# Gathering and scattering the tokens of 32 experts: index column from a copy and two row buffers, in place of a direct index column and four row buffers

## The chip, the cores and the metric

The kernel runs on one core of one Trainium2 chip. Its engines are TensorE (PE), VectorE (DVE), ScalarE (ACT), GpSimd (POOL) and SyncE (SP), which issues most of the DMAs. The metric is the device time of one execution in microseconds. Lower is better.

## The reference

One decoder layer over 512 tokens of width 1024: a mixing part (dilated attention, a convolution branch, an mLSTM and their gated merge), then a mixture of experts, then a per-layer embedding and a last RMSNorm. The change touches only the mixture of experts. Each token chooses one of four groups and, in it, two of eight experts:

```python
lg = (hf @ w_rg) + b_rg                        # 4 groups, top 1
le = ((hf @ w_re) + b_re).reshape(t, 4, 8)     # 8 experts of the group, top 2
wts = p_g[:, None] * softmax(top_v)
eid = g_sel[:, None] * 8 + top_i
# for every expert e, over the tokens that chose it:
hb = silu(xb @ w_gate[e]) * (xb @ w_up[e])     # 1024 -> 256
y  = (hb @ w_down[e]) * w[:, None]             # 256 -> 1024
# out[token] += y, for its two experts
```

So 1024 rows (512 tokens, two experts each) are spread over 32 experts. All numbers are float32.

## The kernel before

Everything ahead of the experts (projections, attention, convolution, mLSTM, merge, router) takes the first 780 us of the trace or so, and the change leaves it as it is. The router ends in a table in HBM with 64 places for each expert: which token stands in a place, in which row of `expert_rows` its result goes, and its weight. GpSimd writes the table with eight indirect DMAs (L1569). SP loads it back as the tile `table` [128, 48, 4], in which the column n belongs to expert n. A token's row of 1024 numbers is handled as two halves of 512, so that the 64 places of an expert fill 128 partitions: partition p < 64 holds the first half of the token in place p, and partition p + 64 the second.

Then come 32 expert steps. In step n:

- SP loads the weights of expert n (`we`, 24 KB on each of 128 partitions) into one of four slots. The load for expert n + 4 is issued when `down(n)` has read the slot (`down_done`).
- GpSimd gathers the token rows of an expert from `normed` in HBM into `xr` (line 1582, `gather_rows`), by an indirect DMA that takes one index for each partition. At the step's end it scatters `yr` to `expert_rows` in HBM (line 1588, `scatter_rows`).
- TensorE runs `up(n)` (16 matmuls, two passes each, so 32 in the trace), then `turn_block(n + 1)`: it waits for the gather of block n + 1 and transposes it (L1024). Then come `turn_hidden(n)` (L1040), for which it waits for the swish of VectorE, and `down(n)` (four matmuls, 8 in the trace). In the trace `down(n)` and `up(n + 1)` stand as one piece of 40 matmuls on L755.
- ScalarE computes a sigmoid for the swish (L700), copies the transposed hidden block (L705), and scales the result by the token's weight into `yr` (L712, `scale_rows`, semaphore `y_scaled`).
- VectorE computes the swish (L1474, L1476) and spreads the transposed block into `xT` (L1467).

The tiles `xr` and `yr` have four buffers each, all in `mT` (`ROWS = 4`). GpSimd first issues four gathers. Then, for each n, it waits until block n is transposed (`rows_turned`), issues the gather of block n + 4 into the buffer that has come free, waits for `y_scaled` n + 1 and issues the scatter of block n. The offsets of both DMAs are read straight from a column of `table`: the loop over the 32 experts is written out, so the column's address is a constant. ScalarE's loop is written out as well, and `scale_rows(n)` waits for the scatter of block n - 4, from the fifth block on. TensorE, VectorE and SP have loops of four steps each.

Both indirect DMAs go through the DMA queue of GpSimd (q0, software_dynamic in the profile), and all of SP's DMAs through q1. The page gives the share of both as one of the same 16 DMA engines.

When a step is over, the last scatter must have landed. Then GpSimd sets `ov_all` (the memset of L1621), SP loads the rows of `expert_rows`, and the embedding part and the last norm follow.

Of the kernel before, what the change touches and what calls it, by code (L numbers as in the profile page):

```python
# [35 lines left out]
P = 128  # L36
D = 1024
SEQ = 512
# [26 lines left out]
ROWS = 4  # L65
# [56 lines left out]
def build(nc, x, consts, chan, if_bias, r_bias, g_final, w_cm, w_tm, w_if, w_gate, w_branch, w_out,  # L122
# [5 lines left out]
    with ExitStack() as ctx:  # L128
# [131 lines left out]
        xr = [mflat[:, b * 512:(b + 1) * 512] for b in range(ROWS)]  # L260
        yr = [mflat[:, (ROWS + b) * 512:(ROWS + b + 1) * 512] for b in range(ROWS)]
# [139 lines left out]
        blank_stored = sem("blank_stored")  # L401
        rows_gathered = [sem(f"rows_gathered{b}") for b in range(ROWS)]
# [10 lines left out]
        rows_scattered = [sem(f"rows_scattered{b}") for b in range(ROWS)]  # L413
# [22 lines left out]

        SCATTERED = NEXP // ROWS * 16

# [103 lines left out]
        def _(act):  # L542
# [164 lines left out]
            def scale_rows(n, b2, slot, scattered):  # L707

                act.wait_ge(down_done, n + 1)
                if scattered is not None:  # L710
                    act.wait_ge(rows_scattered[slot], scattered)
                act.activation(yr[slot], Y[b2][:, :], ACT.Copy, scale=table_w(n)).then_inc(y_scaled, 1)  # L712
# [4 lines left out]
            for n in range(NEXP):  # L717
                gate_sigmoid(n, n % 2)
                hidden_copy(n, n % 2)
                scale_rows(n, n % 2, n % ROWS, n // ROWS * 16 if n >= ROWS else None)  # L720
            for b in range(ROWS):
                act.wait_ge(rows_scattered[b], SCATTERED)
            with act.If(n_over > 0):
                with act.Fori(0, MAX_OVER) as j:
                    with act.If(j < n_over):
                        gate_sigmoid(NEXP + j, 0)
                        hidden_copy(NEXP + j, 0)
                        scale_rows(NEXP + j, 0, 0, SCATTERED + j * 16)

# [23 lines left out]
        def _(pe):  # L753
# [264 lines left out]
            def turn_block(n, slot, gathered, value, first=False):  # L1018

                pe.wait_ge(gathered, value)  # L1020
                if not first:
                    pe.wait_ge(xT_ready, n)
                for k in range(KD // 2):
                    last = pe.transpose(TR[:, k * P:(k + 1) * P], xr[slot][:, k * P:(k + 1) * P], ident)  # L1024
                last.then_inc(rows_turned, 1)
# [34 lines left out]
            def expert_step(n, i, b, gu_unused=False, last_one=False):  # L1060
                b2 = b % 2
# [460 lines left out]
        def _(pool):  # L1522
            pool.memset(blank[:, :, :], 2 * OUT_OF_RANGE).then_inc(ready, 1)
            pool.wait_ge(ready, 1)
            for half in range(2):
                slots = slice(half * BLK // 2, (half + 1) * BLK // 2)
                pool.dma_start(table_dram.rearrange("(j b) w -> j b w", b=NBLK)[slots], blank[slots, :, :])\
                    .then_inc(blank_stored, 16)
            pool.wait_ge(blank_stored, 32)
# [36 lines left out]
            pool.memset(mflat[:, 0:ROWS * 512], 0.0).then_inc(ready, 1)  # L1566
# [19 lines left out]
            def scatter_rows(slot, row_halves, done):  # L1586

                pool.indirect_dma_start(out=expert_halves,  # L1588
                                        out_offset=bass.IndirectOffsetOnAxis(ap=row_halves, axis=0),
                                        in_=yr[slot], in_offset=None, bounds_check=4 * SEQ - 1,  # L1590
                                        oob_is_err=False).then_inc(done, 16)
# [12 lines left out]
            for b in range(ROWS):  # L1604
                pool.wait_ge(rows_scattered[b], SCATTERED)
            with pool.If(n_over > 0):
                with pool.Fori(0, MAX_OVER) as j:
                    with pool.If(j < n_over):
                        take_wait(0)
                        pool.tensor_copy(gidx[:, 0:1, :], table[:, bass.ds(NEXP + j, 1), 0:2]).then_inc(idx_copied, 1)  # L1610
                        pool.wait_ge(idx_copied, 2 * j + 1)
                        take_wait(1)
                        gather_rows(0, gidx[:, 0, 0:1], ov_gathered)
                        pool.wait_ge(y_scaled, NEXP + 1 + j)
                        take_wait(0)
                        pool.tensor_copy(sidx[:, 0:1, :], table[:, bass.ds(NEXP + j, 1), 0:2]).then_inc(idx_copied, 1)
                        pool.wait_ge(idx_copied, 2 * j + 2)
                        take_wait(1)
                        scatter_rows(0, sidx[:, 0, 1:2], rows_scattered[0])
# [71 lines left out]
```

## Time and profile before

| | us |
|---|---|
| median of 3 runs | 1153.51 (1152.51 to 1155.96) |
| the profiled execution | 1152.51 |
| its span, from the first instruction to the last | 1150.7 |
| TensorE busy (matmul) | 1006.4 (87%) |
| VectorE busy | 435.5 (38%) |
| ScalarE busy | 288.0 (25%) |
| GpSimd busy | 174.3 (15%) |
| mean granted TensorE clock | 0.931 of full speed |

A DMA issue on GpSimd is counted as busy only for the time in which the descriptors are written. The transfer itself stands nowhere as a row of its own. Its end is seen where an instruction waits for it: "[2.48 <-DMA mT<-normed,table]" says that the engine was idle for 2.48 us, until a gather had landed. In the chain of work that ended last, a DMA's piece lasts from its issue to the instruction that it let go. The granted clock is given as a share of full speed: 1.00 is 2.4 GHz, and the other level is half of it, 1.2 GHz. TensorE is the busiest engine over the whole span, which says little on the expert steps; they have to be read by themselves.

### The profile page before, as it was taken

Reading aid. Unit: us, or ns where it says so; the run is one execution under the profiler, and the core shown is the slowest. Engines: PE = TensorE matmul, PEld = TensorE weight load, DVE = VectorE, ACT = ScalarE, POOL = GpSimd, SP = SyncE. Lnnn points to the kernel's source line nnn. Section 1 sums busy time; section 2 is a strip of 40 time slices with the busy share of each in tenths; the row PEclk is TensorE's granted clock in tenths of the full one; section 3 lists DMA queues with packets and bytes.
Section 4 is the critical chain, followed back from the end, with each engine's and each line's share of the span. In section 5 each row is a group of like instructions: output and inputs, shape, how many; then the busy total and the mean of one; then the engine's idle time right before and its main releaser. Section 6 shows DMA issues by size and latency. Waiting matters only on the chain.

```text
span 1150.7 us, 12392 instructions
## 1 busy us (share of the span) xinstructions
PE 1006.4 (87%) x4516; PEld 667.0 (58%) x4516; DVE 435.5 (38%) x952; ACT 288.0 (25%) x474; POOL 174.3 (15%) x184
## 2 busy tenths in 40 slices
PE   6789999989999997999999999975888778888596
PEld 6568677867767784666666664472444344444242
DVE  5496449338643933542222211232111111111443
ACT  3322432533343234321111100111111111111333
POOL 0131330340133022000000000003222222221000
PEclk9989899989989995999999999957899989998798
DMA  5211032004102001252222216071699999997400
GB/s 206 91 55 56 1 110 86 6 1 146 55 0 93 34 27 55 83 228 83 83 82 82 82 39 272 36 292 11 247 424 427 429 426 397 405 428 311 169 37 36
DMA packets 29072, 176.37 MB, mean 153 GB/s; under 512 B 11836, under 2 KB 12220, under 8 KB 22768
## 3 DMA queue, kind: packets, MB, share of 16 engines
q1 hardware_dynamic: 23600, 167.41, 36.9%
q0 software_dynamic: 5440, 8.54, 2.0%
q8 instruction: 19, 0.31, 0.1%
q14 instruction: 13, 0.11, 0.0%
HBM read 171.59 MB, written 12.71 MB: 160 GB/s over the span
## 4 chain that ended last, share of the span: by engine, by line
PE 63%; DMA 12%; DVE 10%; issue 9%; ACT 3%; POOL 1%; DVEq 0%; SPq 0%; POOLq 0%; ACTq 0%
PE bank L755 61%; DMA mT<-normed,table 10%; DVE arena L1233 2%; DVE low_parts L1166 2%; DVE arena L1273 1%; DMA arena<-in_w_branch 1%; PE bank L975 1%; PE bank L847 1%; DVE hT_parts L1161 1%; DMA x_sb<-in_x 0%; PE bank L783 0%; PE bank L1040 0%; ACT yT L705 0%; DMA table<-table_dram 0%; ACT mT L712 0%
## 5 line engine op out<-in xcount | busy, mean ns | idle before, releaser
L755 PE MATMUL bank<-arena 128*128 128x64 f32 (+7 forms) x624 | 186.7, 451 | 23.1 <-DVE arena L1257 8.9
L755 PE MATMUL bank<-arena,yT 128*64 128x256 f32 (+1 forms) x1280 | 185.0, 446 | 12.7 <-ACT yT L705 11.7
L755 PE MATMUL bank<-mT_parts,low_parts 128*128 128x512 f32 x448 | 178.8, 399 | 0.0
L755 PEld LDWEIGHTS bank<-arena 128*128 128x128 f32 (+1 forms) x624 | 108.5, 215 | 97.5 <-issue 70.2
L755 PE MATMUL bank<-mT_parts,x_parts 128*128 128x512 f32 x320 | 139.5, 436 | 17.4 <-DVE low_parts L1166 13.6
L755 PEld LDWEIGHTS bank<-arena,yT 128*64 128x64 f32 x1280 | 93.0, 143 | 96.7 <-issue 46.8
L755 PE MATMUL bank<-hT_parts,x_parts 128*128 128x512 f32 x320 | 129.6, 405 | 0.0
L1166 DVE TENSOR_TENSOR low_parts<-arena,x_parts 128x1024 fp32r<-128x1024 f32 (+1 forms) x44 | 62.3, 1415 | 149.8 <-ACT x_parts L569 118.4
L755 PEld LDWEIGHTS bank<-mT_parts,low_parts 128*128 128x128 f32 x448 | 85.8, 192 | 20.3
L755 PE MATMUL bank<-yT,arena 128*128 128x512 f32 x192 | 86.3, 592 | 0.0
L755 PEld LDWEIGHTS bank<-mT_parts,x_parts 128*128 128x128 f32 x320 | 61.8, 193 | 39.8 <-issue 18.8
L1474 DVE TENSOR_TENSOR yT<-bank,yT 128x128 f32<-128x128 f32 x32 | 9.3, 292 | 195.7 <-ACT yT L700 172.5
L1233 DVE SCALAR_TENSOR_TENSOR arena<-arena,chn 128x512 f32<-128x512 f32 x116 | 80.4, 758 | 0.0
L755 PEld LDWEIGHTS bank<-hT_parts,x_parts 128*128 128x128 f32 x320 | 61.9, 194 | 19.0 <-issue 5.7
L755 PE MATMUL bank<-arena,hT 128*128 128x512 f32 (+1 forms) x192 | 71.9, 528 | 0.8 <-DVE hT L1125 0.8
L1273 DVE CUSTOM_DVE_ANT_0 arena<-bank,arena 128x128 f32<-128x128 f32 (+3 forms) x96 | 38.7, 453 | 72.4 <-issue 60.0
L1588 POOL DMA_INDIRECT expert_rows<-mT,table x32 | 32.1, 1002 | 189.9 <-ACT mT L712 189.9
L755 PEld LDWEIGHTS bank<-yT,arena 128*128 128x128 f32 x192 | 36.3, 189 | 37.1 <-issue 35.0
L755 PEld LDWEIGHTS bank<-arena,hT 128*128 128x128 f32 x192 | 39.0, 243 | 31.5 <-issue 30.3
L755 PE MATMUL bank<-mT_parts,cm_high_b 128*128 128x512 f32 x128 | 50.8, 397 | 3.2 <-DVE low_parts L1166 3.2
L1024 PE MATMUL bank<-cst,mT 128*128 128x128 f32 x128 | 22.8, 305 | 34.0 <-DMA mT<-normed,table 34.0
L667 ACT ACTIVATE arena<-bank 128x512 f32<-128x512 f32 x24 | 14.3, 595 | 145.5 <-PE bank L755 145.5
(224 smaller groups left out, 1154.8 us busy)
## 6 DMA issues: line engine op xcount, KB each, us to landing
arena<-in_w_expert SPq DMA_DIRECT2D x32, 3072.0 KB
arena<-in_w_cm SPq DMA_DIRECT2D x32, 512.0 KB, 3.6
arena<-in_w_gate SPq DMA_DIRECT2D x8, 1536.0 KB, 6.5
arena<-in_w_tm SPq DMA_DIRECT2D x4, 1536.0 KB, 6.7
arena<-in_w_branch SPq DMA_DIRECT2D x8, 768.0 KB, 8.0
x_sb<-in_x SPq DMA_DIRECT2D x8, 512.0 KB, 5.6
arena<-in_w_out SPq DMA_DIRECT2D x1, 4096.0 KB, 12.1
arena<-in_w_pg SPq DMA_DIRECT2D x2, 2048.0 KB
```

The source lines that it names most:

```text
L667: act.activation(sgm[:, br], (PA, S_1, S_16)[br][:, :], ACT.Sigmoid).then_inc(gate_read, 1)
L755: return pe.matmul(out, lhsT, rhs, start=start, stop=stop)
L847: last = pe.transpose(TR[:, j * P:(j + 1) * P], psm[:, u % 2, j * P:(j + 1) * P], ident)
L975: last = pe.transpose((S_16, OUT)[half][:, k * P:(k + 1) * P], x_sb[:, t, (4 * half + k) * P:(4 * half + k + 1) * P], ident)
L1024: last = pe.transpose(TR[:, k * P:(k + 1) * P], xr[slot][:, k * P:(k + 1) * P], ident)
L1161: dve.tensor_tensor(h_low[:, k, :], hT[:, k, :], h_high[:, k, :].bitcast(F32), ALU.subtract).then_inc(h_split[0], 1)
L1166: dve.tensor_tensor(low, weights, high.bitcast(F32), ALU.subtract).then_inc(done, 1)
L1233: dve.scalar_tensor_tensor(cacc[:, j % 2], ypad[:, j:j + SEQ], w31(j), cacc[:, j % 2], ALU.mult, ALU.add).then_inc(conv_step, 1)
L1273: dve.tensor_tensor_reduce(out=sc[:, u % 2, at:at + width], in0=bank[:, 0:width], in1=bias[:, s, b0:b0 + width], scale=1.0, scalar=-3e38, ...
L1474: dve.tensor_tensor(sgx[b2], GU[b2][:, 0:P], sgx[b2], ALU.mult).then_inc(gate_mul, 1)
L1588: pool.indirect_dma_start(out=expert_halves, out_offset=bass.IndirectOffsetOnAxis(ap=row_halves, axis=0), in_=yr[slot], in_offset=None, bo ...
```

## The change

The tiles `xr` and `yr` have two buffers each. GpSimd and ScalarE run the expert steps in a loop of four. Because the column of `table` is then chosen by a register, GpSimd first copies the column into a small tile (`gidx` for the gather, `sidx` for the scatter), waits for its own copy, and the indirect DMA reads its indices there. `take_wait` is a one-element addition that takes up a wait. Two gathers are issued ahead of the loop, and in it the gather of block n + 2 where that of block n + 4 was. ScalarE's `scale_rows(n)` waits for the scatter of block n - 2. The clearing of the row buffers (L1566) covers 1024 columns in place of 2048. The path for experts with more than 64 tokens is rewritten to the same pattern.

```diff
-        xr = [mflat[:, b * 512:(b + 1) * 512] for b in range(ROWS)]
-        yr = [mflat[:, (ROWS + b) * 512:(ROWS + b + 1) * 512] for b in range(ROWS)]
+        xr = [mflat[:, b * 512:(b + 1) * 512] for b in range(2)]
+        yr = [mflat[:, (2 + b) * 512:(3 + b) * 512] for b in range(2)]
...
             n_over = act.value_load(ctl[0:1, 0:1], min_val=0, max_val=MAX_OVER)
-            for n in range(NEXP):
-                gate_sigmoid(n, n % 2)
-                hidden_copy(n, n % 2)
-                scale_rows(n, n % 2, n % ROWS, n // ROWS * 16 if n >= ROWS else None)
+            with act.Fori(0, NEXP // RING) as i:
+                for b in range(RING):
+                    gate_sigmoid(RING * i + b, b % 2)
+                    hidden_copy(RING * i + b, b % 2)
+                    scale_rows(RING * i + b, b % 2, (1 + 2 * i + b // 2) * 16)
...
                 if not last_one:
-                    turn_block(n + 1, (b + 1) % ROWS, rows_gathered[(b + 1) % ROWS], (i + (b + 1) // ROWS + 1) * 16)
+                    turn_block(n + 1, other, rows_gathered[other], (2 * i + (b + 1) // 2 + 1) * 16)
...
-            pool.memset(mflat[:, 0:ROWS * 512], 0.0).then_inc(ready, 1)
+            pool.memset(mflat[:, 0:D], 0.0).then_inc(ready, 1)
...
-            def gather_rows(slot, token_halves, done):
-
-                pool.indirect_dma_start(out=xr[slot], out_offset=None, in_=normed_halves,
-                                        in_offset=bass.IndirectOffsetOnAxis(ap=token_halves, axis=0),
+            def gather(b2, col, done, count):
+
+                take_wait(0)
+                pool.tensor_copy(gidx[:, b2:b2 + 1, :], table[:, bass.ds(col, 1), 0:2]).then_inc(idx_copied, 1)
+                pool.wait_ge(idx_copied, count + 1)
+                take_wait(1)
+                pool.indirect_dma_start(out=xr[b2], out_offset=None, in_=normed_halves,
+                                        in_offset=bass.IndirectOffsetOnAxis(ap=gidx[:, b2, 0:1], axis=0),
                                         bounds_check=2 * SEQ - 1, oob_is_err=False).then_inc(done, 16)
...
-            for n in range(ROWS):
-                gather_rows(n, table[:, n, 0:1], rows_gathered[n])
+            gather(0, 0, rows_gathered[0], 0)
+            gather(1, 1, rows_gathered[1], 1)
...
-            for n in range(NEXP):
-                slot = n % ROWS
-                if n + ROWS < NEXP:
+            def serve(n, b2, gathers, scattered):
+
+                if gathers is not None:
                     pool.wait_ge(rows_turned, n + 1)
-                    gather_rows(slot, table[:, n + ROWS, 0:1], rows_gathered[slot])
+                    pool.wait_ge(rows_gathered[b2], gathers)
+                    gather(b2, n + 2, rows_gathered[b2], 2 + 2 * n)
                 pool.wait_ge(y_scaled, n + 1)
-                scatter_rows(slot, table[:, n, 1:2], rows_scattered[slot])
-            for b in range(ROWS):
+                pool.wait_ge(rows_scattered[b2], scattered)
+                scatter(b2, n, rows_scattered[b2], NEXP + n if gathers is None else 3 + 2 * n)
+
+            with pool.Fori(0, NEXP // RING - 1) as i:
+                for b in range(RING):
+                    serve(RING * i + b, b % 2, (2 * i + b // 2 + 1) * 16, (1 + 2 * i + b // 2) * 16)
+            for n in range(NEXP - RING, NEXP):
+                serve(n, n % 2, (n // 2 + 1) * 16 if n + 2 < NEXP else None, (1 + n // 2) * 16)
```

`scatter` is written like `gather`, with `sidx` and its second column. On GpSimd, at the start of the expert steps, this stood in a row before (the names in the brackets are the semaphores that an instruction waits for; the last two rows repeat for each expert):

```order
L1582 DMA mT<-normed,table 128x512 [waits ready,n2_stored,table_loaded]
L1582 DMA mT<-normed,table 128x512 x3
L1596 TENSOR_LOAD ctl [waits routed]
L1596 ISA x2
L1582 DMA mT<-normed,table 128x512 [waits rows_turned]
L1588 DMA expert_rows<-mT,table 2048x512 [waits y_scaled]
```

And this is what stands there now, for one expert inside the loop (an ISA row is a register or wait instruction; the number of a line is that of the changed file):

```order
L1607 ISA [waits rows_turned]
L1577 TENSOR_TENSOR takes_wait<-cst 1x1 [waits rows_gathered0]
L1582 ISA
L1582 COPY gidx<-table 128x2
L1583 ISA
L1577 TENSOR_TENSOR takes_wait<-cst 1x1 [waits idx_copied]
L1585 DMA mT<-normed,gidx 128x512
L1577 TENSOR_TENSOR takes_wait<-cst 1x1 [waits rows_scattered0,y_scaled]
L1591 ISA
L1591 COPY sidx<-table 128x2
L1592 REGISTER_ALU
L1577 TENSOR_TENSOR takes_wait<-cst 1x1 [waits idx_copied]
```

The scatter's DMA (L1594) follows. Each of the two DMAs now has three small instructions ahead of it on GpSimd, and the gather in this place belongs to the block two experts ahead, not four.

## Rows read from the trace of the kernel before

**Rows 1.** The page: DMA busy in tenths and GB/s, in 40 slices of 28.8 us

```profile
DMA  5211032004102001252222216071699999997400
GB/s 206 91 55 56 1 110 86 6 1 146 55 0 93 34 27 55 83 228 83 83 82 82 82 39 272 36 292 11 247 424 427 429 426 397 405 428 311 169 37 36
```

**Rows 2.** The chain that ended last, 780 to 1075 us: start us, us, what

```profile
802.45 3.34 DMA mT<-normed,table
...
883.81 27.78 DMA mT<-normed,table
...
956.30 27.15 DMA mT<-normed,table
...
1012.60 24.17 DMA mT<-normed,table
...
1065.71 2.72 DMA expert_rows<-mT,table
```

**Rows 3.** One step in order of time: start us, us, engine, line, what [idle before]

```profile
863.01 0.66 PE L1024 MATMUL bank<-cst,mT 128*128 128x128 f32 x4
...
864.80 5.39 PE L755 MATMUL bank<-arena,yT 128*64 128x512 f32 x40 [0.37 <-ACT yT L705]
...
866.78 0.69 ACT L712 ACTIVATE mT<-bank,table 128x512 f32<-128x512 f32 x1 [2.04 <-PE bank L755]
...
868.27 1.00 POOL L1588 DMA_INDIRECT expert_rows<-mT,table  x1 [4.78 <-ACT mT L712]
869.58 1.03 POOL L1582 DMA_INDIRECT mT<-normed,table  x1 [0.30 <-issue]
...
870.12 0.66 PE L1024 MATMUL bank<-cst,mT 128*128 128x128 f32 x4
```

**Rows 4.** TensorE in order of time, 885 to 1066 us

```profile
884.78 0.66 PE L1024 MATMUL bank<-cst,mT 128*128 128x128 f32 x4 [0.36 <-DMA mT<-normed,table]
...
974.51 0.66 PE L1024 MATMUL bank<-cst,mT 128*128 128x128 f32 x4 [1.85 <-DMA mT<-normed,table]
...
983.50 0.66 PE L1024 MATMUL bank<-cst,mT 128*128 128x128 f32 x4 [2.47 <-DMA mT<-normed,table]
...
984.63 7.08 PE L755 MATMUL bank<-arena,yT 128*64 128x512 f32 x40 [0.37 <-ACT yT L705]
991.64 0.66 PE L1024 MATMUL bank<-cst,mT 128*128 128x128 f32 x4
...
1053.36 0.66 PE L1024 MATMUL bank<-cst,mT 128*128 128x128 f32 x4
```

**Rows 5.** GpSimd in order of time, 700 to 1150 us

```profile
818.45 1.01 POOL L1588 DMA_INDIRECT expert_rows<-mT,table  x1 [9.68 <-ACT mT L712]
...
1032.64 1.00 POOL L1588 DMA_INDIRECT expert_rows<-mT,table  x1 [4.78 <-ACT mT L712]
1043.72 0.99 POOL L1588 DMA_INDIRECT expert_rows<-mT,table  x1 [10.08 <-ACT mT L712]
...
1065.71 0.97 POOL L1588 DMA_INDIRECT expert_rows<-mT,table  x1 [6.14 <-ACT mT L712]
```

**Rows 6.** Stretches: length, busy us of PE, PEld, DVE, ACT, POOL; granted clock, DMA share, GB/s

```profile
818.00:897.00 79.00, 68.85 (x494) 36.42 (x491) 13.18 (x33) 13.57 (x33) 22.37 (x22) 1.00 1.01 422
...
940.00:1004.00 64.00, 51.50 (x339) 26.55 (x341) 8.92 (x22) 9.38 (x22) 14.22 (x14) 0.92 0.99 404
```

**Rows 7.** GpSimd's groups by line and shape: count, busy us, mean ns, idle before

```profile
L1541 POOL TENSOR_TENSOR takes_wait<-cst 1x1 f32<-1x1 f32 x4 | 1.6, 401 | 0.3
L1539 POOL COPY slope_now<-cst 128x6 f32 x4 | 1.3, 328 | 24.6 <-DVE ecol L1203 23.6 <-ACT arena L638 1.1
```

**Rows 8.** The DMA queues (packets, MB, share) and issues (count, KB each)

```profile
q0 software_dynamic: 5440, 8.54, 2.0%
...
arena<-in_w_expert SPq DMA_DIRECT2D x32, 3072.0 KB
```

More of the change, by code:

```diff
@@ L64 @@
 RING = 4
-ROWS = 4
 Q0, K0, V0, CONV0, MQ0, MK0, MV0, MO0, IF0, GATE0 = (
@@ L400, in build @@
         idx_copied = sem("idx_copied")
-        blank_stored = sem("blank_stored")
-        rows_gathered = [sem(f"rows_gathered{b}") for b in range(ROWS)]
+        rows_gathered = [sem("rows_gathered0"), sem("rows_gathered1")]
         rows_turned = sem("rows_turned")
@@ L412, in build @@
         y_scaled = sem("y_scaled")
-        rows_scattered = [sem(f"rows_scattered{b}") for b in range(ROWS)]
+        rows_scattered = [sem("rows_scattered0"), sem("rows_scattered1")]
         ov_w = sem("ov_w")
@@ L435, in build @@
         TM_AFTER, TM_TILE_AT = 4, 10
-        SCATTERED = NEXP // ROWS * 16
+        SCATTERED = (1 + NEXP // 2) * 16
         CM_ORDER = 8
@@ L1015, in _, with turn_block @@
                 ple(t)
-            def turn_block(n, slot, gathered, value, first=False):
+            def turn_block(n, b2, gathered, value, first=False):
                 pe.wait_ge(gathered, value)
@@ L1023, in turn_block @@
                 for k in range(KD // 2):
-                    last = pe.transpose(TR[:, k * P:(k + 1) * P], xr[slot][:, k * P:(k + 1) * P], ident)
+                    last = pe.transpose(TR[:, k * P:(k + 1) * P], xr[b2][:, k * P:(k + 1) * P], ident)
                 last.then_inc(rows_turned, 1)
@@ L1527, in _ @@
                 pool.dma_start(table_dram.rearrange("(j b) w -> j b w", b=NBLK)[slots], blank[slots, :, :])\
-                    .then_inc(blank_stored, 16)
-            pool.wait_ge(blank_stored, 32)
+                    .then_inc(rows_scattered[half], 16)
+            for half in range(2):
+                pool.wait_ge(rows_scattered[half], 16)
             pool.wait_ge(if_projected, T)
@@ L1588, in scatter_rows, with scatter @@
+            def scatter(b2, col, done, count):
+                take_wait(0)
+                pool.tensor_copy(sidx[:, b2:b2 + 1, :], table[:, bass.ds(col, 1), 0:2]).then_inc(idx_copied, 1)
+                pool.wait_ge(idx_copied, count + 1)
+                take_wait(1)
                 pool.indirect_dma_start(out=expert_halves,
-                                        out_offset=bass.IndirectOffsetOnAxis(ap=row_halves, axis=0),
-                                        in_=yr[slot], in_offset=None, bounds_check=4 * SEQ - 1,
+                                        out_offset=bass.IndirectOffsetOnAxis(ap=sidx[:, b2, 1:2], axis=0),
+                                        in_=yr[b2], in_offset=None, bounds_check=4 * SEQ - 1,
@@ L1605, in _ @@
+            with pool.Fori(0, NEXP // RING - 1) as i:
[3 more added lines that the diff above has]
+                serve(n, n % 2, (n // 2 + 1) * 16 if n + 2 < NEXP else None, (1 + n // 2) * 16)
+            for b in range(2):
+                pool.wait_ge(rows_gathered[b], NEXP // 2 * 16)
                 pool.wait_ge(rows_scattered[b], SCATTERED)
+            pool.wait_ge(rows_turned, NEXP)
@@ L1608, in _ @@
                     with pool.If(j < n_over):
[L1609 to L1613, printed above, removed]
-                        pool.wait_ge(y_scaled, NEXP + 1 + j)
[L1615 to L1619, printed above, removed]
+                        pool.wait_ge(rows_turned, NEXP + j)
+                        gather(0, NEXP + j, ov_gathered, 2 * NEXP + 2 * j)
+                        pool.wait_ge(y_scaled, NEXP + 1 + j)
+                        scatter(0, NEXP + j, rows_scattered[0], 1 + 2 * NEXP + 2 * j)
                         pool.wait_ge(rows_scattered[0], SCATTERED + (j + 1) * 16)
```

14 lines of the change are left out of this document (6 added, 8 removed).

## The prediction

> **What bounds the kernel now.** I read the page's slices first. From the slice at 690 us on, the DMA engines are busy wherever expert weights load, and from 806 to 1036 us the row DMA shows nines, with 397 to 431 GB/s [rows 1]. The expert steps are the only part that the change touches, so TensorE's 87% over the span says nothing here. What counts is one step, then what a step takes when something is late.
>
> One step without a wait is seen between two transposes of gathered blocks: 870.12 - 863.01 = 7.1 us [rows 3]. TensorE has matmuls in nearly all of it. That is the engine's own pace.
>
> The DMA engines have a slower one. A step moves 3072 KB = 3.15 MB of weights, and q0 adds 8.54 MB / 32 = 0.27 MB of gathered and scattered rows [rows 8], together 3.41 MB. From 818 to 897 us the engines were busy all the time (share 1.01) and moved 422 GB/s [rows 6]. 3.41 MB / 422 GB/s = 8.1 us a step. So TensorE's 7.1 us can only be kept on credit: weights and gathers that are ahead. The whole loop says the same: 32 scatters start from 818.45 to 1065.71 us [rows 5], 31 steps in 247.3 us, 8.0 us each.
>
> Next the chain of waits, for what is late when the credit is gone. It is not the weights. The chain's long pieces are gathers: 27.78, 27.15 and 24.17 us from issue to the transpose that waited, against 3.34 us for the first gather, when no weights load [rows 2]. A gather of 0.13 MB thus stands in q0 behind others, and each gets through slowly while weight packets occupy the same engines. The pace of that queue can be read: from 884.78 to 983.50 us the transposes that wait for gathers follow one another in 11 steps, 8.97 us a step [rows 4]. Each step puts one gather and one scatter in the queue, so a transfer takes 4.5 us there. The piece of 27.78 us is then 6 transfers: the gather itself and the five that were still ahead of it. The kernel with four buffers has this depth. It runs 11 steps at 7.1 us while the queue fills, then at the queue's pace, until the weights have caught up and the queue empties. Over the 20 steps from 884.78 to 1053.36 us [rows 4], which hold both, a step took 8.43 us.
>
> The trace agrees in this with the Trainium skill (DMA: Bandwidth & Descriptors, section Queues, rings and completion order), by which an engine takes turns between the queues, packet by packet, so that a small transfer pays by its packets and not by its bytes. By the bytes alone the gather would need 0.13 MB / 422 GB/s = 0.3 us. The numbers below use the rows only.
>
> **The change part by part.** *The index copies.* Each DMA on GpSimd gets two one-element additions and a copy ahead of it. The nearest rows are 401 and 328 ns [rows 7]: 2 x 0.40 + 0.33 = 1.13 us, with the small gaps 1.2 us. Bounds: 0.8 us (a copy of two columns in place of six, and one of the additions done while the engine would wait) and 2 us (each register instruction and the semaphore of the copy cost like the 0.30 us ahead of an issue, [rows 3]). On the path they stand twice: ahead of the first gather, for which everything waits (+1.2), and ahead of the last scatter, which must land before the rows are loaded back (+1.2; the scatter's 2.72 us of [rows 2] stay).
>
> *When a gather starts.* Let T(n) be the start of the transpose of block n. The result of block n - 1 is scaled at T(n) + 4.5 (866.78 + 0.69 - 863.01, [rows 3]). The scatter starts 0.8 us later, the gather 1.3 us after it (868.27, 869.58), so at T(n) + 6.6. It is the gather of block n + 4, wanted at T(n) + 4 x 7.1 = T(n) + 28.4, and has 22 us. Now there are two copies ahead of it, so it starts at T(n) + 9.0, and it is that of block n + 2, wanted at T(n) + 2 x 7.1 = T(n) + 14.2. That leaves 5.2 us. With the unloaded 3.34 us it would be in time. Behind weights it isn't: its own 4.5 us plus what is left of its scatter's 4.5, issued 2.5 us earlier, is at least 6.5 us.
>
> *What a step then takes.* Let P be the step. (a) The DMA engines' work gives P of at least 8.0 to 8.1. (b) The queue's pace with weights always pending gives 8.97. (c) The two-step round of block n to block n + 2 is 2P = 9.0 + wait: with 6.5 us it gives 7.8, with scatter, gather and the full 3.34 us in a row (12.3) it gives 10.7. Above 8.1 the weights aren't always pending: load n + 4 starts only when down(n) is done, so at P = 8.6 there is a gap of some 0.5 us in each step, in which the queue gets through at its unloaded pace. That pulls P from 8.97 down towards 8.1. The nearest row with both effects is the 8.43 us of the kernel before, which still has twice the depth. I take P = 8.6, between it and 8.97, and keep 8.0 and 10.7 as ends.
>
> *The clock.* At P = 8.6 TensorE waits 1.5 us more in each step. After a wait of 1.85 us the matmuls ran at full clock, after one of 2.47 us the next 40 took 7.08 us in place of 5.39 [rows 4], which is the half clock for a part of them. So the forecast stays just under it; each wait that goes over costs 1.7 us or more, part of which the queue uses to catch up.
>
> *At no cost.* The smaller memset lies behind router work. The scatter's and ScalarE's new wait for the scatter of two blocks before: that scatter is ahead of a gather in the queue that TensorE has already used. Behind ScalarE's wait would stand the next sigmoid, and if the scatter were late by 1 us, each step would take up to 1 us more. ScalarE's loop jump comes after the scaling, where it is idle for 2 us or more anyway; GpSimd uses 2 x (1.2 + 1.3) = 5 us of a step.
>
> **The sum.** The execution took 1152.5 us, span 1150.7 and 1.8 around it. First gather +1.2. From scatter 0 to scatter 27 before: 1032.64 - 818.45 = 214.2 us [rows 5]. After: gathers 0 to 2 find an empty queue, so 2 steps of 7.1, then 25 of 8.6, 229.2 us: +15.0. From scatter 27 to 31 before: 33.1 us, with one step of 11.1 [rows 5]. After, one of 8.6, one of 7.8 and two near 7.1, since the last weights are in: 30.7 us, -2.4. Last scatter +1.2. Together +15.0, 1167.5 us. This execution lies 1.0 us below the median of 1153.5, so I say 1168. One tenth of a microsecond in P is 2.5 us.
>
> **The rivals.**
> *A, hidden.* The weights set the pace and the gathers arrive with them: P = 8.0. Then 214.2 us are as before, the tail and the two copies cancel: 1152.5, or 1155 if the tail gains nothing. For it speaks that the DMA engines are full either way; against it that in 11 steps the gather was late and not the weights. The Trainium skill has a rule that leads here (DMA: Bandwidth & Descriptors, Anatomy of one DMA, its fit of about 2.0 us plus bytes / 436 GB/s): a gather would need 2.3 us, less than the 5.2 us left. It agrees roughly with the 3.34 us with no load, not with 27.78.
> *B, latency decides.* Each pair of transfers finds a fresh load of weights and pays all of it, P near 10, with waits over 2.5 us and the clock at half in many steps: 14.2 + 250 - 214.2 = +50, 1203 us. Against it: the gap between loads would be 1.9 us in each step, enough to empty the queue.
> *C, faster.* A queue with at most four transfers never lets a gather grow old. The long waits (2.47 us and the step of 11.1) and their slow clock go, and a short queue costs the weights less: P = 7.9, and 4 steps of 7.1 at the end. 14.2 + 197.5 - 214.2 = -2.5, tail -4.6, copies +2.4: 1147.8. It decides if the gather lands within 6.8 us of its start (2 x 7.9 - 9.0); the 6.5 us from above is close to it, but holds only with an otherwise empty queue.
> *D, the copies are dear.* If a register-indexed copy and its wait take 2 us each time, a gather starts at T(n) + 10.6 and P is some 0.6 us longer: 1183 + 2, 1185.
>
> **How the numbers follow.** My forecast 0.64, A 0.13, B 0.09, C 0.07, D 0.07. The forecast's own range is P from 8.3 to 9.1, 1160 to 1180. The range goes down to the middle of A and up past D: 1153 to 1190. A change of 0.3% (3.5 us) can be told from none. Faster by more: C, 0.07. Within: A and the lowest end of the forecast, 0.13. Slower: 0.80.
>
> **What would show it.** The first transpose of the experts some 1.2 us later; from about the third block on a wait for the gather in nearly every step, of 1 to 2 us; the steps from one transpose to the next 8.3 to 9 us; in the chain of waits gathers of 6 to 12 us and none near 27; the DMA share a little under 1.00 in the loop; no step with a wait on scatters. The forecast is wrong if the waits stay as rare as before (A or C), or if the granted clock in the loop falls well below 0.9 (B).

## The result, and the profile after

The changed kernel takes 1196.51 us (1194.24 to 1198.41), against 1153.01 us before: 3.8% slower, ratio 1.0379, 95% interval 1.0341 to 1.0416. The forecast was 1168 us with a range to 1190. The direction was right, the size was not: 43.5 us were lost and not 15.

The profiled execution took 1196.28 us with a span of 1194.5. First the page of the changed kernel, with its granted clock, DMA share and GB/s in 40 slices of 29.9 us (it answers to the rows of the page before):

```profile
PEclk9999899989979978999999999579888898888798
DMA  5221032022003022422222070616888888987401
GB/s 199 88 71 36 1 123 71 1 88 88 18 0 123 0 80 79 197 103 80 79 79 79 3 297 35 282 12 260 355 346 366 348 357 329 370 354 276 165 28 43
```

In the eight slices from 836 to 1075 us, which hold most of the expert steps, the DMA engines are no longer full: 8 in the digits, and 329 to 370 GB/s. In the kernel before, seven slices had nines and 397 to 429 GB/s [rows 1] (the prediction's 431 was misread). One row for the same 232 us of each kernel sums it up (length, busy us of PE, PEld, DVE, ACT, POOL, then granted clock, DMA share, GB/s). The changed kernel:

```profile
818.00:1050.00 232.00, 169.19 (x1107) 87.13 (x1105) 30.78 (x75) 38.08 (x80) 75.77 (x197) 0.88 0.89 358
```

The kernel before:

```profile
818.00:1050.00 232.00, 192.72 (x1298) 100.04 (x1295) 35.27 (x87) 35.31 (x86) 56.88 (x56) 0.94 1.00 419
```

The DMA engines move 358 GB/s in place of 419. Their busy share falls from 1.00 to 0.89, so they are idle for some 11% of the time, in a part of the kernel that needs all their throughput.

When they are idle is seen in TensorE's order of time. These are the transposes of four gathered blocks in a row, and the 40 matmuls after the last (start us, us; in brackets the idle time before; it answers to [rows 4]):

```profile
840.39 1.11 PE L1022 MATMUL bank<-cst,mT 128*128 128x128 f32 x4 [6.52 <-DMA mT<-normed,gidx]
...
848.52 0.66 PE L1022 MATMUL bank<-cst,mT 128*128 128x128 f32 x4
...
855.93 0.66 PE L1022 MATMUL bank<-cst,mT 128*128 128x128 f32 x4 [0.22 <-DMA mT<-normed,gidx]
...
869.62 1.11 PE L1022 MATMUL bank<-cst,mT 128*128 128x128 f32 x4 [6.80 <-DMA mT<-normed,gidx]
...
871.32 7.24 PE L753 MATMUL bank<-arena,yT 128*64 128x512 f32 x40 [0.37 <-ACT yT L703]
```

Two steps are quick (8.1 and 7.4 us), the third takes 13.7: TensorE waits 6.80 us for a gather, and then its next 40 matmuls take 7.24 us in place of 5.39. The pattern repeats to the end of the loop: nine long waits, of 5.27 to 6.80 us, and one of 2.44 us between them. The step behind each long wait has no long wait of its own and still takes 7.8 to 9.1 us, where a step without a wait takes 7.1. Over the nine that is 12 us, part of which is the slow clock. The kernel before has 9 us of the same kind, behind five waits of 2.26 to 2.67 us (a further wait of 1.14 us taken off). How much of the loss the clock makes by itself was not measured. The same stretch in four pieces of 7 to 8 us (columns as above):

```profile
841.00:849.00 8.00, 7.63 (x48) 3.74 (x46) 0.74 (x2) 2.53 (x4) 1.99 (x7) 0.79 0.54 189
849.00:856.00 7.00, 5.96 (x44) 2.99 (x43) 1.13 (x3) 1.21 (x3) 3.04 (x8) 1.00 1.01 413
856.00:863.00 7.00, 6.31 (x45) 3.27 (x45) 1.22 (x3) 1.13 (x4) 3.04 (x9) 1.00 0.98 398
863.00:870.00 7.00, 0.38 (x2) 0.38 (x3) 0.58 (x2) 0.15 (x1) 1.09 (x2) 0.63 1.00 427
```

While TensorE waits (863 to 870 us) the weight loads keep the DMA engines full. The idle time comes after the wait has ended, in the round's other end: the engines are busy for only 0.54 of the stretch from 841 to 849 us, right behind the wait of 6.52 us before 840.39. By then all the weight slots are full, and the next load can only be asked for when a step is done. SP's own waits from 800 to 1100 us show this (engine, line, waited for: us in total, times, longest; L479 asks for the weights):

```profile
SPq L479 <- PE bank L753: 257.0, 28, 17.3
```

GpSimd in the same stretch (it answers to [rows 5] and to the GpSimd rows of [rows 3]):

```profile
818.33 1.01 POOL L1594 DMA_INDIRECT expert_rows<-mT,sidx  x1 [0.55 <-issue]
...
827.49 1.07 POOL L1585 DMA_INDIRECT mT<-normed,gidx  x1 [0.53 <-issue]
...
846.08 0.18 POOL L1577 TENSOR_TENSOR takes_wait<-cst 1x1 f32<-1x1 f32 x1 [10.34 <-ACT mT L709]
...
847.20 1.01 POOL L1594 DMA_INDIRECT expert_rows<-mT,sidx  x1 [0.55 <-issue]
...
849.33 1.07 POOL L1585 DMA_INDIRECT mT<-normed,gidx  x1 [0.53 <-issue]
...
854.41 1.01 POOL L1594 DMA_INDIRECT expert_rows<-mT,sidx  x1 [0.55 <-issue]
...
856.54 1.07 POOL L1585 DMA_INDIRECT mT<-normed,gidx  x1 [0.53 <-issue]
...
1075.19 1.01 POOL L1594 DMA_INDIRECT expert_rows<-mT,sidx  x1 [0.55 <-issue]
```

The gather started at 849.33 us is used at 855.93, after 6.6 us, with a wait of 0.22. It was issued just behind the idle stretch. In its last 2 us, from 854 to 856, the gathers' queue (q0) moved 119 packets beside only 39 of the weights' queue (q1), whose share was down to 78% (packets, MB, share of 16 engines):

```profile
q1 hardware_dynamic: 39, 0.57, 78.1%
q0 software_dynamic: 119, 0.14, 19.3%
```

The next one, started at 856.54 us, is the one that TensorE gets at 869.62: 13.1 us. The one of 827.49 us, used at 840.39, took 12.9. The first gather, with no load, took 3.38 us (its piece in the chain of waits):

```profile
801.98 3.38 DMA mT<-normed,gidx
```

The loop makes up nearly all of the loss. From scatter 0 (818.33 us) to scatter 27 (1075.19) it is 256.9 us, where it was 214.2 [rows 5]: 42.7 of the 43.8 us by which the profiled span grew.

### The profile page after: what moved, and what is told of

It is laid out like the page before. It is cut to its first block, busy times and chain, and to the rows that moved or that the text cites. A ratio compares the mean times of both kernels' runs of the same rounds, so it can differ in the third digit from the quotient of the medians.

```text
span 1194.5 us, 12870 instructions
## 1 busy us (share of the span) xinstructions
PE 1012.9 (85%) x4516; PEld 669.6 (56%) x4516; DVE 435.5 (36%) x952; ACT 297.3 (25%) x481; POOL 206.0 (17%) x376
## 3 DMA queue, kind: packets, MB, share of 16 engines
q1 hardware_dynamic: 23600, 167.41, 36.1%
q0 software_dynamic: 5440, 8.54, 1.9%
## 4 chain that ended last, share of the span: by engine, by line
PE 55%; issue 22%; DVE 9%; POOL 6%; DMA 5%; ACT 2%; POOLq 1%; DVEq 0%; SPq 0%; ACTq 0%
PE bank L753 52%; DVE arena L1231 2%; DMA expert_rows<-mT,sidx 2%; POOL mT L1585 2%; DVE low_parts L1164 2%; POOL takes_wait L1577 2%; DMA mT<-normed,gidx 1%; DVE arena L1271 1%; DMA arena<-in_w_branch 1%; POOL expert_rows L1594 1%; PE bank L973 1%; PE bank L845 1%; DVE hT_parts L1159 0%; PE bank L781 0%; DMA x_sb<-in_x 0%
## 5 line engine op out<-in xcount | busy, mean ns | idle before, releaser
L753 PE MATMUL bank<-arena,yT 128*64 128x256 f32 (+1 forms) x1280 | 188.7, 452 | 12.7 <-ACT yT L703 11.8
L1022 PE MATMUL bank<-cst,mT 128*128 128x128 f32 x128 | 25.6, 333 | 74.2 <-DMA mT<-normed,gidx 74.2
L1022 PEld LDWEIGHTS bank<-cst,mT 128*128 128x128 f32 x128 | 16.4, 164 | 88.2 <-DMA mT<-normed,gidx 68.4
L1577 POOL TENSOR_TENSOR takes_wait<-cst 1x1 f32<-1x1 f32 x128 | 23.4, 183 | 185.2 <-ACT mT L709 170.9
```

What stands on the lines that cost most here:

```text
L753: return pe.matmul(out, lhsT, rhs, start=start, stop=stop)
L1022: last = pe.transpose(TR[:, k * P:(k + 1) * P], xr[b2][:, k * P:(k + 1) * P], ident)
L1577: pool.tensor_tensor(takes_wait[:, cell:cell + 1], ones[0:1, 0:1], ones[0:1, 0:1], ALU.add)
```

## The experiments

Fourteen kernels were run besides the changed one, each beside the kernel before on the same chip. Several chips were used, so the ratios compare better than the times. If not said otherwise, they are made from the kernel before. "Direct columns" means that the indices are read from the table without a copy.

| kernel | us | ratio to before, 95% interval |
|---|---|---|
| changed kernel | 1196.5 | 1.0379 (1.0341 to 1.0416) |
| two buffers, direct columns | 1190.9 | 1.0341 (1.0294 to 1.0389) |
| two buffers, copies, no loops | 1193.6 | 1.034 (1.0309 to 1.037) |
| four buffers, copies, no loops | 1152.6 | 1.0 (0.9977 to 1.0023) |
| three buffers, direct columns | 1157.0 | 1.0033 (1.0015 to 1.0051) |
| two buffers, loads one step later | 1192.7 | 1.0349 (1.0316 to 1.0382) |
| two buffers, gather before its step's scaling | 1156.3 | 1.003 (1.0004 to 1.0057) |
| two buffers, gather right ahead of the scatter | 1160.8 | 1.0063 (1.004 to 1.0086) |
| two buffers, 8 KB weight packets | 1153.1 | 0.9992 (0.9978 to 1.0005) |
| changed kernel, 8 KB weight packets | 1152.3 | 0.9991 (0.9973 to 1.0009) |
| four buffers, gather first | 1154.0 | 1.0003 (0.9989 to 1.0017) |
| four buffers, 8 KB packets | 1153.3 | 0.9989 (0.9973 to 1.0005) |
| four buffers, 12 KB packets | 1150.0 | 0.9968 (0.9954 to 0.9982) |
| four buffers, gather first, 12 KB packets | 1149.3 | 0.9961 (0.9945 to 0.9976) |

The fourteenth, with the scatters at the end, was made for its trace alone. It was run once, in 1175.8 us, and leaves out the results of most experts. Against a threshold of 2%, the changed kernel and the three of 1190.9, 1193.6 and 1192.7 us are slower, and all others the same as the kernel before.

**Which part of the change: the buffers.** The edit of the first kernel, in effect:

```diff
-ROWS = 4
+ROWS = 2
```

> The kernel before with two buffers for xr and yr in place of four, and nothing else: the index columns are still read straight from the table, the loops stay written out. Theory Q (queue depth): a gather issued two blocks ahead takes 11 to 13 us in the queue behind weight packets, so the depth alone makes nearly all of the loss: 1185 to 1197 us, the waits on L1024 in long ones of about 6 us every third step as after the change. Rival C (copies): the later start of each gather behind the copies is what pushes it past its time; then two buffers alone stay under 1170 us.

It took 1190.9 us, 37 us more than before, with the same pattern of steps. The same edit halves the buffers of the scatters too, but in its trace, as in that of the changed kernel, ScalarE has no wait on a scatter; what TensorE waits for are the gathers. The copies alone, with four buffers (the scatter is changed in the same way):

```diff
+                if n >= ROWS:
+                    pool.wait_ge(rows_gathered[slot], n // ROWS * 16)
+                copied(gidx, slot, n)
-                gather_rows(slot, table[:, n, 0:1], rows_gathered[slot])
+                gather_rows(slot, gidx[:, slot, 0:1], rows_gathered[slot])
```

> The kernel before with the index copies and their waits ahead of each gather and scatter, four buffers, loops written out. Theory Q: the copies are on the path only ahead of the first gather and the last scatter, about 0.5 us each as the trace after shows (1.1 us from the first addition to the DMA, against 0.4 us less before), so 1153 to 1156 us. Rival C: over 1170 us.

It took 1152.6 us: no difference. So the buffers carry 37 of the 43.5 us. To see where the 5.6 us between 1190.9 and 1196.5 are, the copies were put on top of the two buffers, with the loops still written out:

> Two buffers and the index copies, loops written out; this is the changed kernel without its loops on GpSimd and ScalarE. The two-buffer kernel took 1190.9 us and the changed one 1196.5. Theory: the remaining 5.6 us are the copies, which start each gather 1.3 us later in a round that has no slack (about 9 long waits of 0.6 us more each, 5 us): 1194 to 1198 us. Rival: the loops' register and branch instructions: 1189 to 1192 us.

1193.6 us (1191.3 to 1198.8) lies between the two, and its interval overlaps both of theirs. What the loops and what the copies make of the last 5.6 us stays open.

**Three buffers.**

> Three buffers for xr and yr, direct index columns; TensorE's expert loop is written out, since three doesn't divide four. Theory Q (latency of a gather against the steps that it has): a gather has 6.6 us less than three steps, 14.8 us, against a latency of 13 to 18 us with two or three pairs in the queue. So it is mostly in time: 1153 to 1163 us. Rival (each buffer less costs the same): half of the 37 us of two buffers, 1168 to 1178 us.

1157.0 us: going from four buffers to three costs 3 us, and from three to two another 34. The loss is a step and not a slope: three steps nearly hold a gather's latency (no wait of the loop is over 2.9 us), two don't.

**Why a gather is late: it takes turns with large packets.** One load of expert weights in three DMAs:

```diff
-                sp.dma_start(we[b], w_expert[e, :, :]).then_inc(we_loaded[b], 16)
+                for c in range(PIECES):
+                    cols = slice(c * 6144 // PIECES, (c + 1) * 6144 // PIECES)
+                    sp.dma_start(we[b][:, cols], w_expert[e, :, cols]).then_inc(we_loaded[b], 16)
...
-                pe.wait_ge(we_loaded[b], (i + 1) * 16)
+                pe.wait_ge(we_loaded[b], (i + 1) * 16 * PIECES)
```

> Two buffers as in e1, and each load of expert weights issued as three DMAs of 2048 columns, so that a packet has 8 KB and not 24 KB. Theory T (the engines take turns by packet, so a gather's packet waits for one weight packet): a turn costs a third, a transfer in the gathers' queue takes about 2 us and not 4.5, gathers land in time, 1145 to 1158 us. Rival B (the queues share by bytes, or the gather waits behind all weights issued before it): the same as e1, 1185 us or more.

1153.1 us with two buffers. The bytes and the order are the same, only each load is three DMAs, with packets of 8 KB and not of 24 KB (q1 moves the same 167.41 MB in 32816 packets, where it took 23600). The waits of this kernel from 806 to 1110 us (engine, line, waited for: us in total, times, longest):

```profile
PE bank L758 <- DMA arena<-in_w_expert: 21.4, 20, 1.9
...
PE bank L1027 <- DMA mT<-normed,table: 14.1, 2, 13.4
```

Of the 14.1 us on gathers 13.4 are the first one, before the loop. In their place stand 20 short waits for weights. In the changed kernel TensorE waits for no weights there, only for gathers:

```profile
PE bank L1022 <- DMA mT<-normed,gidx: 60.3, 18, 6.8
```

The decisive run is the same edit on the changed kernel, with its two buffers, copies and loops left alone:

> The changed kernel as it is (two buffers, copies, loops), only each load of expert weights issued as three DMAs of 2048 columns (packets of 8 KB in place of 24 KB). Theory T (turns by packet): as with direct columns, the gathers land in time and the whole loss of 43 us goes: 1152 to 1157 us. Rival: the copies still cost, since they start each gather 1.3 us later: 1160 us or more.

1152.3 us. The whole loss is gone, by an edit that touches neither the gathers nor GpSimd. In the same view:

```profile
PE bank L756 <- DMA arena<-in_w_expert: 17.3, 17, 1.5
...
PE bank L1025 <- DMA mT<-normed,gidx: 7.4, 10, 1.9
```

And the gather that took 12.9 us in the changed kernel takes 8.5 here (827.53 to 835.99 us):

```profile
827.53 1.07 POOL L1588 DMA_INDIRECT mT<-normed,gidx  x1 [0.53 <-issue]
...
835.99 0.66 PE L1025 MATMUL bank<-cst,mT 128*128 128x128 f32 x4 [1.92 <-DMA mT<-normed,gidx]
```

Three smaller DMAs would do the same if an engine took turns by whole DMAs. The packet counts of the queues decide between the two (packets, MB, share of 16 engines). The kernel before, from 840 to 920 us, while transfers pile up in the gathers' queue:

```profile
q1 hardware_dynamic: 1449, 31.68, 92.6%
q0 software_dynamic: 1449, 2.48, 8.1%
```

The changed kernel from 858 to 870 us, during the long wait and just ahead of it:

```profile
q1 hardware_dynamic: 207, 4.69, 91.7%
q0 software_dynamic: 193, 0.35, 7.6%
```

The two queues get through packet for packet: 1449 and 1449, whatever the bytes. The 4.69 MB are 191 packets of 24 KB, beside 193 of the gathers' queue. What a gather has to get through can then be estimated: q0's 5440 packets [rows 8] for 64 gathers and scatters and eight writes of the table are about 5 for each transfer on each of the 16 engines, and a packet of 24 KB takes an engine 24 KB x 16 / 422 GB/s = 0.93 us. Five turns are 4.6 us, close to the 4.5 us a transfer that the prediction had read from the queue's pace. With 8 KB, scatter and gather together would save 6.2 us by this estimate; measured are 4.4, so a part of the latency is not in the turns.

By the Trainium skill (DMA: Bandwidth & Descriptors, section Queues, rings and completion order) an engine goes round the queues that have work, a packet at a time. The trace agrees, with 1449 packets of either queue in 80 us.

**What the 13 us consist of.** Three kernels with two buffers and direct columns; the edits are shown against the two-buffer kernel. The first issues the gather of block n + 3 as soon as block n + 1 is transposed, ahead of the wait for the scaling:

```diff
-                if n + ROWS < NEXP:
-                    pool.wait_ge(rows_turned, n + 1)
-                    gather_block(n + ROWS)
+                if n + 1 + ROWS < NEXP:
+                    pool.wait_ge(rows_turned, n + 2)
+                    gather_block(n + 1 + ROWS)
                 pool.wait_ge(y_scaled, n + 1)
                 scatter_block(n)
```

> Two buffers as in e1, but GpSimd issues the gather of block n + 3 as soon as block n + 1 is transposed, ahead of the scatter of block n, for whose result it otherwise waits. The gather then starts about 5 us earlier in the step and has no scatter of its own step ahead of it in the queue. Theory Q: 13 us of latency less one transfer fit into the 14.2 us of two steps; the waits shrink to 0 to 2 us, 1150 to 1165 us. Rival (the queue's throughput is the limit, whatever the order of issue): 9.0 us a step, 1172 to 1190 us.

1156.3 us. It changes both the start and the place in the queue, so two more runs part them. One has the wait for `y_scaled` ahead of both, then the gather, then the scatter:

> Two buffers, direct columns; after the scaling of block n GpSimd issues first the gather of block n + 3 and then the scatter of block n. The gather starts 1.3 us earlier than in the two-buffer kernel and has the scatter behind it and not ahead of it. Theory S (the scatter ahead is a third of the latency): 4.5 us less, the long waits shrink from 5.5 us to 0 to 2: 1156 to 1170 us. Rival L (only an early start helps, since the packets are delayed by the weights anyway): 1.3 us less in each long wait, 1180 to 1190 us.

1160.8 us: 30 of the 37 us are gone by letting the gather go 1.3 us earlier and ahead of one scatter. GpSimd in this kernel, two gathers:

```profile
834.27 1.03 POOL L1582 DMA_INDIRECT mT<-normed,table  x1 [4.76 <-ACT mT L712]
...
852.62 1.03 POOL L1582 DMA_INDIRECT mT<-normed,table  x1 [7.33 <-ACT mT L712]
```

and TensorE, where they are used, and one before:

```profile
829.10 0.65 PE L1024 MATMUL bank<-cst,mT 128*128 128x128 f32 x4
...
846.61 0.88 PE L1024 MATMUL bank<-cst,mT 128*128 128x128 f32 x4 [2.65 <-DMA mT<-normed,table]
...
863.04 0.66 PE L1024 MATMUL bank<-cst,mT 128*128 128x128 f32 x4 [1.37 <-DMA mT<-normed,table]
```

The gather starts 5.2 us after a transpose (834.27 - 829.10), and takes 12.3 us (834.27 to 846.61) and 10.4 us (852.62 to 863.04). The longest wait of the loop here is 2.7 us. Something is paid for it: the scatter now stands behind the gather, and ScalarE waits for scatters 13 times, 42.6 us in total and at most 3.9 (in the kernel of 1156.3 us 11 times, 35.7 us), which it doesn't do in the changed kernel. The last of the three has no scatters in the loop at all, and ScalarE's waits for them are left out too:

```diff
                 if n + ROWS < NEXP:
                     pool.wait_ge(rows_turned, n + 1)
+                    if n:
+                        pool.wait_ge(y_scaled, n)
                     gather_block(n + ROWS)
-                pool.wait_ge(y_scaled, n + 1)
-                scatter_block(n)
+            pool.wait_ge(y_scaled, NEXP)
+            for n in range(NEXP):
+                scatter_block(n)
```

> Two buffers; each gather is issued after the scaling as in the two-buffer kernel, but the 32 scatters are all issued after the last step, from buffers that have been written over by then, so the results of most experts are not stored; they add 32 x 1.3 = 42 us after the loop. What counts is the step in the trace. Theory S: the gather alone in its queue lands about 9 us after its start, at T(n) + 14.3, just in time: steps of 7.1 to 8.2 us without a wait over 1.5 us. Rival L: the pattern of two quick steps and one long one stays, with waits of 4 us or more.

```profile
824.22 1.00 POOL L1582 DMA_INDIRECT mT<-normed,table  x1 [6.11 <-ACT mT L712]
831.33 1.00 POOL L1582 DMA_INDIRECT mT<-normed,table  x1 [6.11 <-ACT mT L712]
```

```profile
826.42 0.66 PE L1024 MATMUL bank<-cst,mT 128*128 128x128 f32 x4 [0.32 <-DMA mT<-normed,table]
...
835.38 0.66 PE L1024 MATMUL bank<-cst,mT 128*128 128x128 f32 x4 [2.16 <-DMA mT<-normed,table]
```

No wait in its loop is over 2.2 us. The gather of 824.22 us is used at 835.38, after 11.2 us. From 826.5 to 828.9 us q0 moves one packet, and from 828.9 to 835.3 us 79: so with nothing ahead of it 4.7 us pass from the start of the issue to its first turns (the whole gather took 3.4 us without load), and 6.4 us in the turns. 11.2 us is more than the 9 us expected, so even a gather with no scatter ahead doesn't fit into the 9 us that are left at that start (14.2 - 5.3), and most steps have a small wait. The expectation of no wait over 1.5 us and no step over 8.2 us was missed (2.16 us, and 8.96 us from 826.42 to 835.38). What the scatter adds is seen against the changed kernel: 13.1 us from the gather's start, 15.2 from the start of the scatter ahead of it (854.41 to 869.62). 15.2 - 11.2 = 4.0 us for one more transfer in the queue.

**Why the idle time doesn't help.** Loads issued one step later, so that fewer are outstanding:

```diff
                 for b in range(RING):
-                    sp.wait_ge(down_done, RING * i + b + 1)
+                    sp.wait_ge(down_done, RING * i + b + 2)
                     expert_weights(b, RING * (i + 1) + b)
```

> Two buffers as in e1, but the load of the weights of expert n + 4 is issued one step later, when down(n + 1) is done, so that at most two loads are outstanding and not three. Theory P (the loads that pile up during two quick steps are what the third gather must take turns with; they keep the engines full for 13 us and leave them idle afterwards): with one load less the gap comes every step, the long waits shrink to 1 to 3 us, the mean step falls from 9.4 to about 8.7: 1165 to 1180 us. Rival R (the latency depends only on the packets ahead of it in its own queue, and DMA time lost is lost): 1190 us or more, since the weights now come late too.

1192.7 us, so theory P fell, whose range was 1165 to 1180. Three transposes from the middle (the last after a wait of 5.27 us), of a pattern of two quick steps and a long one as before the edit:

```profile
900.42 0.66 PE L1024 MATMUL bank<-cst,mT 128*128 128x128 f32 x4
...
907.83 0.66 PE L1024 MATMUL bank<-cst,mT 128*128 128x128 f32 x4 [0.22 <-DMA mT<-normed,table]
...
919.99 1.11 PE L1024 MATMUL bank<-cst,mT 128*128 128x128 f32 x4 [5.27 <-DMA mT<-normed,table]
```

And two stretches of it, the last of the three waits and what follows it (columns as above):

```profile
908.00:919.00 11.00, 6.20 (x45) 3.17 (x44) 1.76 (x5) 1.24 (x3) 2.06 (x3) 0.90 1.01 422
920.00:928.00 8.00, 7.63 (x46) 3.97 (x46) 0.69 (x1) 0.96 (x2) 1.59 (x2) 0.77 0.69 250
```

Two loads outstanding keep the engines full during the wait (1.01), and the idle time follows it (0.69), just as with three.

**A version that beats both.** Since four buffers run at the DMA engines' rate, little was to be had:

> The kernel before (four buffers), but GpSimd issues the gather of block n + 5 as soon as block n + 1 is transposed, ahead of the scatter of block n. Theory: the step is bound by the DMA engines' work (3.41 MB a step), which this doesn't change; the gathers get 5 us more and the long waits with their half clock become rarer: 1147 to 1153 us. Rival: gathers and scatters in the queue are 4.5 us each under load, whatever their order; no change, 1153 us.

> The kernel before (four buffers) with the weight loads in packets of 8 KB. Theory: the kernel before is bound by the DMA engines' total work, and packets of 8 KB move a little less a second (417 GB/s against 424), so no gain: 1150 to 1155 us, the waits on gathers gone, waits on weights in their place. Rival: the long waits with half clock were worth 10 us: 1143 to 1148 us.

> Four buffers, weight loads in two DMAs of 3072 columns (packets of 12 KB). A turn costs half of before, a gather and a scatter together 4.5 us a step in their queue, under the 7.1 us of a step, so no gather is late, and the engines' rate stays nearer 424 GB/s than with 8 KB: 1147 to 1153 us. Rival: 1153 to 1156 us, as the kernel before.

> Four buffers, gathers issued ahead of the scatter of their step, weight loads in packets of 12 KB. If gathers are in time anyway with 12 KB packets, the order adds nothing to e11: within 2 us of it. Rival: the earlier gathers help where a load's end and a gather meet: 3 us or more under e11.

The order alone gives nothing (1154.0), nor do packets of 8 KB (1153.3). Packets of 12 KB give 1150.0 us, and with the gather first 1149.3 us, 0.4% under the kernel before (ratio 0.9961, interval 0.9945 to 0.9976) and 47 us under the changed one. The gain over the kernel before is small, but clear of the noise. The gain over 12 KB alone, 0.7 us, is within the noise. The row for the best kernel, columns as above, has full clock, and as many GB/s as the kernel before:

```profile
818.00:1050.00 232.00, 190.43 (x1332) 102.84 (x1330) 35.41 (x90) 36.60 (x89) 56.87 (x56) 1.00 1.01 419
```

Four buffers with 8 KB packets have this row:

```profile
818.00:1050.00 232.00, 188.32 (x1319) 101.69 (x1315) 34.23 (x87) 36.00 (x87) 57.86 (x57) 1.00 1.02 415
```

Both are at a DMA share of 1.00 or more. The first moves 419 GB/s and the second 415. That packets of 8 KB are a little slower on the whole and so eat what the missing waits give fits these rows, but the times of the two (1150.0 with 12 KB, 1153.3 with 8 KB) are too close to show it.

## Why the prediction was wrong

- *What bounds the kernel before.* Right. The DMA engines' work bounds a step, and when credit is gone the late item is the gather and not the weights. The runs with small packets show it from the other side: with the gathers in time the kernel takes 1150 to 1153 us, and the waits are for weights.
- *The index copies.* Too dear. The forecast was 1.2 us for each DMA. The trace shows 183 and 174 ns for the two operations, where the nearest rows had 401 and 328 [rows 7]. Ahead of the last scatter the DMA starts 1.2 us after the scaling's end (1109.10 to 1110.30 us), where it was 0.8. So it is 0.4 us at either end and not 1.2. The copy of the gather right behind a scatter costs 0.8 us more: it starts 2.1 us after the scatter (847.20, 849.33) and not 1.3. So a gather starts at T(n) + 7.9 (827.49 after 819.56 us) and not 9.0. With four buffers the copies cost nothing.
- *Where the latency was sized.* This is the step that failed. The bounds of the gather's wait were 6.5 and 12.3 us, from 4.5 us for a transfer in the queue. The lower one assumed a queue that delivers from the moment of issue. Measured are 13.1 us with the scatter ahead, 10.4 and 12.3 with the scatter behind and 11.2 with none, so the upper bound was the size of it, and was still 0.8 us short. 4.5 us a transfer was right as a rate of a full queue; a queue that has just been filled adds the way to its first turn, 4.7 us in the kernel without scatters.
- *What a step takes.* The forecast took P = 8.6 us a step, because the gap between weight loads would come in each step and empty the queue. This term of the sum was mis-sized: measured are (256.9 - 14.2) / 25 = 9.7 us. The prediction's own round 2P = start + latency holds for a late gather, with 7.9 + 13.1 = 21.0 us (848.52 to 869.62: 21.1), so 10.5 us a step; the mean is lower because every third gather, issued just behind the idle stretch, takes only about 6.6 us. The gap is there, 11% of the time as a mean, but it comes after the long wait and not during it: the loads outstanding cover the whole of a late gather's 13 us, and the gap follows. So it makes the next gather quick and doesn't help the late one. The neighbour chosen, 8.43 us with four buffers, was the wrong row to lean on, since a gather has 22 us there and not 6. In the sum this term was +15.0 forecast and +42.7 measured; the tail was -2.4 forecast and +2.0 measured (1075.19 to 1110.30 us, 35.1 where it was 33.1).
- *The clock.* The forecast had it just spared. The long waits of 6 us are far above the 2.47 us of [rows 4], each is followed by a slower step (7.24 us for 5.39 in the matmuls behind the wait of 6.80), and the loop's granted clock is 0.88 where it was 0.94.
- *The rivals.* B came nearest: latency decides, P near 10, 1203 us forecast at a chance of 0.09. It was argued down by the same gap ("enough to empty the queue"). A, with gathers that arrive in time, fails with them: its rule gave a gather 2.3 us, without load it took 3.38, and beside packets of 24 KB 13.1. C is not seen. D named a wrong cause: the two-buffer kernel without copies loses 37 us.
- *The range.* It ended at 1190, though the text had worked out 10.7 us a step as an end of its own. With bounds of 8.0 and 10.7 it should have held 9.7 well inside.

What the text said of the waits on scatters was right: the longest wait of the changed kernel's loop that the profile puts down to one is 0.5 us, twice, on GpSimd.

## What to carry to other kernels

When a small transfer shares the DMA engines with a stream, its latency is set in large part by the stream's packet size and by its place in its own queue. Size the buffers by this latency under load, counted in steps, and not by the bandwidth: with a depth that covers it nearly nothing is lost, and with one buffer less a lot at once (here three buffers cost 3 us and two 37). Before adding buffers, try two cheap edits: cut the stream's packets (24 KB to 8 KB here; with two buffers 12 KB was not tried), and issue the load ahead of the store. And an idle resource relieves a late transfer only if it is idle while the transfer waits; look at the DMA share of the stretch of the wait, not at the mean.

## What the runs showed of the hardware

- Two queues that both had work got through packet for packet, whatever the size of the packets: 1449 packets of the gathers' queue and 1449 of the weights' from 840 to 920 us of the kernel before, with 2.48 and 31.68 MB.
- With the same bytes and four buffers, packets of 24, 12 and 8 KB in the weight stream leave the stretch from 818 to 1050 us at 419, 419 and 415 GB/s, and with 12 KB no wait for a gather is left in the loop.
- A gather of 0.13 MB takes 3.4 us without load, and 10 to 13 us beside a stream of 24 KB packets that keeps the engines full, with at most one scatter ahead of it. With 8 KB packets one took 8.5 us where it had taken 12.9.
- A one-element addition on GpSimd took 183 ns and a copy of two columns 174 ns. The detour through a copied index took 0.4 us more than a direct issue where GpSimd had waited before it, and 0.8 us more right behind another DMA.
